# Depthwise convolution in a chain of eleven rows, its taps spread over mixer and feed-forward

## The edit

The convolution's rows get a buffer `rows` of eleven rows, one for each of the eight channel blocks and three more, in place of the ring `ext` of four and the separate result `cvo`. The result of block c is written over the row of block c-1 (that of block 0 into the ninth row), so block c's first tap waits for all taps of block c-1, and for the state kept from it. In passes 0 and 1 a tap is one instruction of 736 columns instead of two of 368; in pass 2 it stays two, of 608 and 128 columns. The mixer now has 60 taps in passes 0 and 1 and 84 in pass 2, part of them between the gated product and group A's work and part behind it. The next feed-forward takes six a tile from tile 2 on, and in the first two chunks also two (after pass 2: one) for each block of the down products. The layer norm starts at tile 23 (after pass 2: 24), where it was tile 17.

```diff
+    rows = sb("rows", [P, CA + 3, EXB], F32)
+    cvo = [rows[:, (c - 1) % (CA + 1), 0:T] for c in range(CA)]
+    lsum, lsq, lt0, lt1 = rows[:, CA - 1, 0:T], rows[:, CA + 1, 0:T], rows[:, CA + 2, 0:T], exa[:, 0:T]
...
-        return {1: 24, 2: 24, 3: 24, 4: 18, 5: 18, 6: 24}
...
+    def taps_mixer(q, c, n):
+        if q < NPASS - 1:
+            return {1: (3, 3), 2: (4, 3), 3: (4, 3), 4: (0, 3), 5: (0, 3), 6: (2, 2)}.get(c, (0, 0))
+        return (4, 3) if 1 <= c <= 6 else (0, 0)
+
+    def taps_tile(q, j):
+        return 6 if j >= J_TAP else 0
+
+    def taps_down(q, g):
+        return 0 if g > 1 else 2 if q < NPASS - 1 else 1
...
+    def taps(e, q, done, count):
         last = q == NPASS - 1
-        for t in range(first, min(first + count, TAPS)):
+        for t in range(done["taps"], min(done["taps"] + count, TAPS)):
+            done["taps"] += 1
             c, k = divmod(t, WB)
-            b = (c % NEXT) * EXB
...
-                two = [(ext[:, b + i * HN + k:b + i * HN + k + HN], cvo[:, c, i * HN:(i + 1) * HN]) for i in range(2)]
-            for i, (src, dst) in enumerate(two):
+                parts = [(rows[:, c, k:k + T], cvo[c])]
+            for i, (src, dst) in enumerate(parts):
                 if k == 0:
                     e.wait_ge(*dve.at("past", q, c))
                     e.wait_ge(*dve.at("glu", q, c, 1))
-                    if i == 0 and q > 0:
-                        e.wait_ge(*act.at("yb", q - 1, c))
+                    if i == 0 and c > 0:
+                        e.wait_ge(*dve.at("tap", q, c - 1, WB - 1, len(parts) - 1))
+                        if last:
+                            e.wait_ge(*ob_out[c - 1].end())
+                        else:
+                            e.wait_ge(*dve.at("keep", q, c - 1))
...
+    def dve_ln(e, q, done, j, n):
+        taps(e, q, done, taps_tile(q, j) // 2)
...
                 dve_down(e, p, f, g, d, n)
                 if g < NG - 1:
+                    if q is not None and (taps_down(q, g) == 2 or n == 1):
+                        taps(e, q, done, min(taps_down(q, g), 1))
                     continue
...
                 t.then_inc(*dve.up("glu", p, c, n))
+                taps(e, p, done, taps_mixer(p, c, n)[0])
                 e.wait_ge(*act.at("cc", p, c, n))
...
-                if c in own_steps(p):
-                    m = own_steps(p)[c] // 2
-                    taps(e, p, done, m)
-                    done += m
+                taps(e, p, done, taps_mixer(p, c, n)[1])
```

More of the change, by code:

```diff
@@ L23 @@
 NBANK = 8
-NEXT = 4
 class Sig:
@@ L93, in build_program @@
     w2 = sb("w2", [P, NW2, G * P], BF16)
-    cvo = sb("cvo", [P, CA, T], F32)
-    ext = sb("ext", [P, NEXT * EXB], F32)
+    rows = sb("rows", [P, CA + 3, EXB], F32)
     exa = sb("exa", [P, EXA], F32)
@@ L110, in build_program @@
     bank = [es.enter_context(nc.psum_tensor(f"bank{i}", [P, 512], F32)) for i in range(NBANK)]
-    lsum, lsq, lt0, lt1 = (ext[:, i * T:(i + 1) * T] for i in range(4))
+    cvo = [rows[:, (c - 1) % (CA + 1), 0:T] for c in range(CA)]
+    lsum, lsq, lt0, lt1 = rows[:, CA - 1, 0:T], rows[:, CA + 1, 0:T], rows[:, CA + 2, 0:T], exa[:, 0:T]
     mm, act, dve = Sig(), Sig(), Sig()
@@ L122, in build_program @@
     ym_out = [Sig(16) for _ in range(2)]
-    ob_out = [Sig(16) for _ in range(NEXT)]
+    ob_out = [Sig(16) for _ in range(CA)]
     oa_out = Sig(16)
@@ L203, in pieces, with norm_tile @@
         return res
-    def own_steps(p):
-        return {1: 24, 2: 24, 3: 24, 4: 18, 5: 18, 6: 24}
-    TAPS_M = sum(own_steps(0).values())
     TAPS = CA * WB
     J_TAP = 2
-    TAP_J = 8
-    J_LN = J_TAP + (TAPS - TAPS_M + TAP_J - 1) // TAP_J
+    def taps_mixer(q, c, n):
[6 more added lines that the diff above has]
+        return 0 if g > 1 else 2 if q < NPASS - 1 else 1
+    def norm_tile(q):
+        t = 2 * sum(sum(taps_mixer(q, c, 0)) for c in range(CA))
+        for j in range(FC):
+            if t >= TAPS:
+                return j
+            t += taps_tile(q, j)
+            if (j + 1) % G == 0:
+                t += KC * taps_down(q, j // G)
+    J_LN = [norm_tile(q) for q in range(NPASS)]
+    assert max(J_LN) + 9 + CA - 1 < FC and all((j + 6) % G for j in J_LN)
     def prog_pe(e):
@@ L276, in ffn @@
                             norm_sum(("n3", p), 1)
-                    if q is not None and n == 1 and j == J_LN + 5:
+                    if q is not None and n == 1 and j == J_LN[q] + 5:
                         ln_sum(q, 0)
@@ L394, in act_ln @@
     def act_ln(e, q, j, n):
-        c = 2 * (j - J_LN) + n
+        c = 2 * (j - J_LN[q]) + n
         if 0 <= c < CA:
[L398 to L401, removed]
+            e.wait_ge(*all_taps(q))
             if c >= 3:
                 e.wait_ge(*dve.at("lsq", q, c - 2))
-            e.activation(out=(lsq if c == 0 else lt0 if c % 2 else lt1), in_=cvo[:, c, :],
+            e.activation(out=(lsq if c == 0 else lt0 if c % 2 else lt1), in_=cvo[c],
                          func=AF.Square).then_inc(*act.up("lsqr", q, c))
-        if j == J_LN + 7:
+        if j == J_LN[q] + 7:
             n0, nl = half1[n]
@@ L410, in act_ln @@
                          bias=EPS).then_inc(*act.up("lsd", q, n))
-        c = j - (J_LN + 9)
+        c = j - (J_LN[q] + 9)
         if 0 <= c < CA and n == 1:
@@ L414, in act_ln @@
             e.wait_ge(*(ym_out[c % 2].at(q, c - 2, 1) if c >= 2 else ym_out[c % 2].at(q, CA - 2 + c, 0)))
-            e.activation(out=yst[:, c % 2, :], in_=cvo[:, c, :], func=AF.Silu, scale=cw[:, c, WA + WB + 1:WA + WB + 2],
+            e.activation(out=yst[:, c % 2, :], in_=cvo[c], func=AF.Silu, scale=cw[:, c, WA + WB + 1:WA + WB + 2],
                          bias=cw[:, c, WA + WB + 2:WA + WB + 3]).then_inc(*act.up("yb", q, c))
@@ L498, in dve_down @@
                                op0=ALU.mult, op1=ALU.add).then_inc(*dve.up("down", p, f, g, d, n))
-    def taps(e, q, first, count):
+    def taps(e, q, done, count):
         last = q == NPASS - 1
-        for t in range(first, min(first + count, TAPS)):
+        for t in range(done["taps"], min(done["taps"] + count, TAPS)):
+            done["taps"] += 1
             c, k = divmod(t, WB)
-            b = (c % NEXT) * EXB
             if last:
                 ln, e1 = T - 2 * SMP, SB + T - 2 * SMP
-                two = [(ext[:, b + k:b + k + ln], cvo[:, c, 0:ln]),
-                       (ext[:, b + e1:b + e1 + 2 * (SB + SMP)].rearrange("p (s w) -> p s w", w=SB + SMP)[:, :, k:k + SMP],
-                        cvo[:, c, ln:T].rearrange("p (s w) -> p s w", w=SMP))]
-            else:
-                two = [(ext[:, b + i * HN + k:b + i * HN + k + HN], cvo[:, c, i * HN:(i + 1) * HN]) for i in range(2)]
-            for i, (src, dst) in enumerate(two):
+                parts = [(rows[:, c, k:k + ln], cvo[c][:, 0:ln]),
+                         (rows[:, c, e1:e1 + 2 * (SB + SMP)].rearrange("p (s w) -> p s w", w=SB + SMP)[:, :, k:k + SMP],
+                          cvo[c][:, ln:T].rearrange("p (s w) -> p s w", w=SMP))]
+            else:
+                parts = [(rows[:, c, k:k + T], cvo[c])]
+            for i, (src, dst) in enumerate(parts):
                 if k == 0:
@@ L525, in taps, with all_taps @@
                                            op1=ALU.add).then_inc(*dve.up("tap", q, c, k, i))
[L527 to L532, removed]
+    def all_taps(q):
+        return dve.at("tap", q, CA - 1, WB - 1, 1 if q == NPASS - 1 else 0)
+    def dve_ln(e, q, done, j, n):
+        taps(e, q, done, taps_tile(q, j) // 2)
+        if j == J_LN[q]:
             if n == 0 and q == NPASS - 1:
-                for s in range(NEXT):
-                    e.wait_ge(*ob_out[s].end())
+                e.wait_ge(*ob_out[CA - 1].end())
             for c in range(1 + 4 * n, min(5 + 4 * n, CA)):
-                e.wait_ge(*dve.at("tap", q, CA - 1, WB - 1, 1))
+                e.wait_ge(*all_taps(q))
                 if c > 1:
                     e.wait_ge(*dve.at("lsum", q, c - 1))
-                e.tensor_tensor(out=lsum, in0=cvo[:, 0, :] if c == 1 else lsum, in1=cvo[:, c, :],
+                e.tensor_tensor(out=lsum, in0=cvo[0] if c == 1 else lsum, in1=cvo[c],
                                 op=ALU.add).then_inc(*dve.up("lsum", q, c))
-        c = 2 * (j - J_LN) + n - 1
+        c = 2 * (j - J_LN[q]) + n - 1
         if 0 < c < CA:
@@ L547, in dve_ln @@
             e.tensor_tensor(out=lsq, in0=lsq, in1=(lt0 if c % 2 else lt1), op=ALU.add).then_inc(*dve.up("lsq", q, c))
-        if j == J_LN + 6:
+        if j == J_LN[q] + 6:
             n0, nl = half1[n]
@@ L560, in dve_ln @@
                                    in1=lt0[:, n0:n0 + nl], op0=ALU.mult, op1=ALU.subtract).then_inc(*dve.up("lvar", q, n))
-        if j == J_LN + 8:
+        if j == J_LN[q] + 8:
             n0, nl = half1[n]
@@ L565, in dve_ln, with dve_ffn @@
             e.reciprocal(out=lsq[:, n0:n0 + nl], in_=lt0[:, n0:n0 + nl]).then_inc(*dve.up("lrs", q, n))
-        c = j - (J_LN + 9)
```

(42 more changed lines are left out.)

## The program it belongs to

```python
D_MODEL = 2048; D_A = D_B = 1024; CONV_A_W = 3; CONV_B_W = 31; D_FF = 5632

def _layer(x, st_a, st_b, ...):
    x = x + 0.5 * _swiglu(_rmsnorm(x, ffn1_norm), ffn1_w_gate, ffn1_w_up, ffn1_w_down)
    h = _rmsnorm(x, mix_norm)
    z = h @ w_in
    b_gate, c_gate, v_a, u_b, g_b = jnp.split(
        z, [D_A, 2 * D_A, 3 * D_A, 3 * D_A + D_B], axis=-1)
    conv_a, new_a = _causal_dwconv(c_gate * v_a, st_a, conv_a_w)
    y_a = b_gate * conv_a
    u = u_b * jax.nn.sigmoid(g_b)
    conv_b, new_b = _causal_dwconv(u, st_b, conv_b_w)
    y_b = jax.nn.silu(_layernorm(conv_b + conv_b_bias.astype(conv_b.dtype), conv_b_ln_g, conv_b_ln_b))
    x = x + jnp.concatenate([y_a, y_b], axis=-1) @ w_out
    x = x + 0.5 * _swiglu(_rmsnorm(x, ffn2_norm), ffn2_w_gate, ffn2_w_up, ffn2_w_down)
    return x, new_a, new_b
```

## The kernel as it stood

| what | value |
|---|---|
| times of the kernel before, three runs | 5145.48, 5826.1, 5932.2 us |
| the profiled execution's own time | 5144.98 us |
| its span, slowest core | 5143.4 us |
| spans of the eight cores | 5129.5 to 5143.4 us |
| granted clock of TensorE, mean | 0.976 to 0.977 |
| TensorE busy with matmuls | 4875.2 us (95%) |
| VectorE busy | 2188.7 us (43%) |
| ScalarE busy | 580.1 us (11%) |
| HBM read and written | 1052.30 and 45.35 MB |

### Profiler output for the unedited kernel

The page is one execution under the profiler, slowest core; times in us unless marked ns, Lnnn a source line. Parts: engine busy times, 40 slices in busy tenths (PEclk is TensorE's granted clock), DMA queues, the critical chain, the costliest instruction groups (busy, mean ns, idle before and its releaser), DMA issues.

```text
span 5143.4 us, 81748 instructions; the slowest of 8 cores (5129.5 to 5143.4 us)
## 1 busy us (share of the span) xinstructions
PE 4875.2 (95%) x30792; PEld 3029.5 (59%) x30792; DVE 2188.7 (43%) x4267; ACT 580.1 (11%) x1119; POOL 570.7 (11%) x1084
## 2 busy tenths in 40 slices
PE   5999998899999989999999999997999997999997
PEld 3666655566665546666655666664566664566664
DVE  3111159865224887522388664314311114411114
ACT  1000011101101010110100100101100001100001
POOL 0111100011111101111100011110011110011110
PEclk9999999999999989999999999998999998999998
DMA  6666776566767746666776677788666676665665
GB/s 124 105 102 104 115 157 128 87 103 100 124 106 148 142 77 101 108 116 113 137 156 127 99 111 109 114 144 162 125 108 103 101 118 134 125 108 97 112 108 106
DMA packets 196367, 599.66 MB, mean 117 GB/s; under 512 B 25232, under 2 KB 31632, under 8 KB 195984
## 3 DMA queue, kind: packets, MB, share of 16 engines
q0 software_dynamic: 155520, 503.39, 61.6%
q1 hardware_dynamic: 40464, 91.04, 5.5%
HBM read 1052.30 MB, written 45.35 MB: 213 GB/s over the span
## 4 chain that ended last, share of the span: by engine, by line
PE 81%; DVE 9%; issue 7%; DMA 2%; SPq 1%; ACT 0%; DVEq 0%; ACTq 0%; POOLq 0%
PE bank L235 81%; DVE cvo L524 3%; DVE h L488 2%; DVE tmp L670 1%; DVE rstd L473 1%; DVE acc L466 1%; DMA x<-x 1%; DVE x L612 1%; SPq L819 1%; DMA x<-xin 0%; DMA w<-wdn 0%; PE bank L252 0%; DVE exa L657 0%; ACT sqt L358 0%; DVE tmp L667 0%
## 5 line engine op out<-in xcount | busy, mean ns | idle before, releaser
L235 PE MATMUL bank<-h,w 128*128 128x368 bf16 (+1 forms) x20736 | 3296.2, 321 | 116.7 <-DVE ext L649 81.4
L235 PEld LDWEIGHTS bank<-h,w 128*128 128x128 bf16 x20736 | 2037.4, 98 | 1376.5 <-issue 213.5
L235 PE MATMUL bank<-actb,w 128*128 128x368 bf16 (+1 forms) x8448 | 1312.8, 318 | 5.7 <-DMA w<-wdn 5.7
L235 PEld LDWEIGHTS bank<-actb,w 128*128 128x128 bf16 x8448 | 824.7, 98 | 490.1 <-issue 8.6
L586 DVE TENSOR_TENSOR actb<-tmp,bank 128x368 bf16<-128x368 f32 (+1 forms) x528 | 281.7, 534 | 1821.9 <-PE bank L235 1819.2
L497 DVE SCALAR_TENSOR_TENSOR x<-bank,x 128x368 f32<-128x368 f32 (+1 forms) x768 | 413.0, 538 | 809.7 <-PE bank L235 809.7
L524 DVE SCALAR_TENSOR_TENSOR cvo<-ext,cws,cvo 128x368 f32<-128x368 f32 (+2 forms) x1440 | 750.1, 595 | 0.4 <-DVE cvo L524 0.4
L383 ACT ACTIVATE tmp<-bank 128x368 f32<-128x368 f32 (+1 forms) x528 | 250.7, 475 | 3257.9 <-PE bank L235 2985.0
L749 POOL DMA_DIRECT2D w<-wgu x528 | 279.1, 535 | 2208.9 <-PE bank L235 2197.3
L756 POOL DMA_DIRECT2D w<-wdn x384 | 203.1, 537 | 1411.0 <-PE bank L235 1389.5
L235 PE MATMUL bank<-ymix,w 128*128 128x368 bf16 (+1 forms) x1536 | 245.4, 324 | 46.5 <-DVE x L725 46.5
(11 more groups left out here) (43 smaller groups left out, 469.3 us busy)
## 6 DMA issues: line engine op xcount, KB each, us to landing
w<-wgu POOLq DMA_DIRECT2D x528, 512.0 KB, 7.0
w<-wdn POOLq DMA_DIRECT2D x384, 352.0 KB, 5.8
w<-win POOLq DMA_DIRECT2D x120, 512.0 KB, 7.8
x<-x SPq DMA_DIRECT2D x96, 368.0 KB, 9.6
w<-wout POOLq DMA_DIRECT2D x48, 512.0 KB, 8.7
x<-xin SPq DMA_DIRECT2D x48, 368.0 KB, 10.2
y<-x SPq DMA_DIRECT2D x32, 368.0 KB, 6.2
ym<-yst SPq DMA_DIRECT2D x48, 184.0 KB, 5.6
```

The source lines that it names most:

```text
L235: t = e.matmul(ps[:, 0:nl], lhsT=lhs(k), rhs=rhs[:, k, n0:n0 + nl], start=(k == 0), stop=(k == nk - 1))
```

## Expected

VectorE, not TensorE, was taken to set the mixers' pace. Waits of 81.4 us plus about 33 and 4 us of clock made 118 us; less 6 us, 5145 less 112 gave 5033 us, range 5016 to 5080.

## Timing with the edit

Run time went down by 2.4%.

The kernel after takes 5019.64 us (median of five runs) where the kernel before takes 5145.48 us. The ratio is 0.9756, with a 95% interval from 0.9744 to 0.9767, so it is faster by 126 us or 2.4%. The forecast was 5033 us. In some executions of each kernel one or more pairs of cores ran at a lower granted clock and took longer; those in which it cost over 1.5% are not compared.

The account below looks back on a forecast made before the run.

Parts of the forecast that it names:

- The waits and the clock: Three mixers: TensorE's 81.4 us of waits for the gated product go, plus about 33 and 4 us of lower clock.
- held back 6 us: Last mixer: its 84 remaining taps nearly fill VectorE, so 6 us of the 118 us gain are left out.
- The clock in the last mixer: Last mixer: about 4 us gained because TensorE's matmuls no longer run at a lower granted clock.
- the clock in the first two mixers: First two mixers: 1351 matmuls need 210.5 us against 226.9 us busy; 16 us each, about 33 us.
- a wide tap saves nothing: Mixer taps of 736 columns: about 1.0 us each, no less than before, since each waits for the one before.
- The rival: Behind the down groups: TensorE stalls at six chunks, 20 to 25 us each; time near 5170 us; no chance stated.
- run 10% over: The rival's condition: taps behind the down groups take VectorE 10% longer than a group's time on TensorE.

## Review

### Why the prediction was right, and which terms were off

**The main cause.** The time fell by 126 us because VectorE no longer sets the pace of the three mixers. Before, 132 taps of the convolution stood between the blocks of each mixer in VectorE's program, and TensorE waited 81.4 us for the gated product queued behind them. Now 60 (84 in the last mixer) stand there, and it waits for none. With 132 taps a mixer put back at their old places on the new rows the kernel took 5157.9 us, with waits of 91.6 us (a ratio to the kernel before of 1.0016, from 0.9990 to 1.0043): nothing else in the change gives time. With the same 60 and 84 taps, but none of them ahead of group A's work, it took 5019.1 us: their number counts, not their place in a block. What the eleven rows give is the freedom to move them: in the ring of four, block c + 4 wrote over the row of block c, so the taps of four blocks, 124 of them, had to be done before block 7's product.

**The waits and the clock were the right two terms.** The prediction took 81.4 us of waits, all of which went, and added 37 us (about 33 in the first two mixers together and 4 in the last) for matmuls that ran on a lower granted clock in the mixers (226.9 us for 1351 matmuls against 155.8 ns each elsewhere). Measured from mixer to mixer, and from the last mixer to the feed-forward behind it, the gain was 49.7, 47.4 and 24.7 us, of which 31.9, 32.2 and 17.3 us are the waits by stretch; what is left is 17.8, 15.2 and 7.4 us, 40 in all. That agrees with the 227 us in which TensorE was busy in each of the first two mixers, 16 us more than its matmuls need at full clock. The clock makes up most of it: by their own busy time the same matmuls of 368 columns were faster by about 15, 15 and 9 us (1345 of them took 225.4 us in the first and 225.7 us in the second, and then 1654 took 259.4 us, which is 211 us for 1345; in the last 1264 took 208.5 and then 199.3 us). Beside it small waits for the normalized activations went (2.2 us in each of the first two mixers), and waits of 1.6 and 1.9 us for weights came in the second and the last. The two go together: with 100 taps in the mixer, waits of 22.5 us came with a granted clock of 0.97 to 0.99, and with 132 taps 91.6 us came with 0.92. The Trainium skill, TensorE: Matmul & The Clock Gate, section "What's actually happening", says that a gate lowers the array's clock from 2.4 to 1.2 GHz when TensorE has been idle. The trace agrees: 32 matmuls behind a wait of 8.32 us took 213 ns each, a mean between the 155.8 ns of full clock and twice that.

**The mis-sized terms.** The forecast was 112 us of gain and 126 were measured. It held back 6 us because the last mixer "nearly fills VectorE" with its 84 taps. It does not: VectorE was busy 187.25 of its 274 us, and with 96 taps there (and 76 in the others) the kernel took 5021.83 us and still had no such wait. The clock in the last mixer was set at 4 us, for which no row was given, and gave 9. The same sum as for the first mixer would have given 14.5 us for the last window of before (304.89 us busy, less 1864 matmuls at 155.8 ns), of which 5 us were still there after. These two terms are some 11 us of the 14; the clock in the first two mixers gave about 3 us less than its 33. Some 4 us more lie outside the mixers and are no effect of the change: they come of comparing the slowest core of one execution with the slowest of another. The stretch behind the last mixer took 2226.9 to 2234.9 us over the cores before, with the slowest core at the upper end, and 2228.6 to 2230.4 us after.

**That a wide tap saves nothing was right, and where VectorE is the limit it is even a loss.** The prediction put a wide tap at 1.0 us, no less than two halves; in a row it took 1.09 us. One instruction of 736 columns looks cheaper than two of 368, which last 0.983 against twice 0.595 us. But a tap adds into its own result. A wide one waits for its direct predecessor and begins every 1.09 us, two halves in turn begin every 1.02 us. Where VectorE sets the pace that showed: with 132 wide taps the stretches from the first two mixers' start to the layer norm took 593.7 and 594.7 us, with 132 in halves on the same rows 587.7 and 588.7 us, 6 us less each. With 60 wide taps against 60 in halves the spans were 5017.5 and 5019.7 us, no difference that one run of the latter can show. The Trainium skill, VectorE: DVE Perf Modes, section "The TRN2 errata — SBUF-src ops pay a fixed extra latency per instruction", says that the latency of SBUF is paid once by one large tile and again by each of many small ones, and advises 512 elements or more. For one isolated instruction the durations here agree (0.983 us against twice 0.595 us); for a chain of dependent ones the measurement went the other way, and it decides.

**The rival did not come.** The feared stall was behind the down products, where VectorE's work for a group, put at 1.55 us, was to run 10% over TensorE's 1.72 us. It took 1.43 us, and VectorE then stood idle for 0.28 us at each group. In the 374 us of the first feed-forward with these taps, up to the layer norm, TensorE had no idle time, and VectorE was busy 247.9 us.

**Why it is not a matter of each tap.** Counts of 60, 76, 100 and 132 taps in the first two mixers (84, 96, 120 and 132 in the last) gave spans of 5017.5, 5020.2, 5061.8 and 5156.4 us. A block of the mixer is 160 matmuls, 25 us of TensorE. On VectorE it needs some 7 us beside the taps (3.5 us for each half, in the trace of before), so 16 taps of 1.09 us just fit and 20 do not, which is an estimate from those rows. Behind blocks 4 and 5 of the first two mixers come 9 to 11 us more, in which VectorE adds up the squares for the next norm. There the two longest waits of the kernel before end (8.54 and 8.32 us), and there and behind fall all three waits of the first mixer with 100 taps; in that kernel these two blocks, of 12 taps, took VectorE 28.6 and 30.5 us, as long as the blocks of 20 taps ahead (28.1 to 29.5 us). Eight banks let TensorE run ahead for part of what is missing, and so 100 taps cost little and 132 much. The loss at 100 taps, 44 us, is a third of that at 132 (which holds some 12 us for the wide taps). The Trainium skill, Perfetto Trace Analysis, section "Optimization Strategy", says that where the most contended engine changes over time between regimes, interleaving the regimes may help. The windows of the kernel before agree, with VectorE busy 232.6 of 261 us in a mixer and 188.6 of 327 us in the feed-forward behind it.

### What to carry to other kernels

Cost a stage by what each engine needs in one block, not by its mean over the kernel: VectorE was busy 43% of the span before and after, and it cost 126 us. When the engine that limits a stage carries work that nobody waits for yet, look for the buffer that forces it to stand there, and move just enough; beyond the point where the stage fits, moving more gives nothing (76 taps left and 60 left: 5020.2 and 5017.5 us). Look for what else the engine does in single blocks, as a mean over the stage hides it. A chain of in-place updates runs better as two interleaved chains than as one of twice the width, if its engine is the limit: 6 us less for 132 taps here.

### What the runs showed of the hardware

- A wait of TensorE costs more than its length: 81.4 us of waits in the mixers came with some 39 us of slower matmuls, nearly half as much again.
- VectorE instructions that do not wait for the one just before them overlap with it: of 0.595 us each, one begins every 0.512 us. With a wait for the direct predecessor, one of 0.601 us begins 0.71 us after it, and ones of 0.983 us begin every 1.09 us. Where VectorE was the limit, this made two narrow instructions cheaper than one wide.
